# Third layer's side chains on fewer steps, with producer and consumer of one hand-over on the same step

## The diff under test

Some hand-overs between engines that took two steps of a chain now take one, and chains become shorter by that. The same instructions are issued; only the step, and with it the place in each engine's sequence, moves. In the S5 set-up (`s5c`) the powers are computed in two steps instead of three, and the six wide operations behind them in two steps instead of six. In the attention chains (`gla`, `diff`) ScalarE's copy of the normed head (`OS`) moves to the step in which VectorE writes it (`ob`), VectorE's rest moves one step up, and the scores (`SC`) move to the step in which ScalarE writes `KTM`. The chains of the gates (`g12`, `g0`, `gg`, `gl`) and of lambda lose a step or two in the same way.

```diff
@@ -60,4 +60,4 @@
     "tail": 8, "heads": 64, "eo": 1, "dt": 1, "dts": 9, "xv": 2, "zs": 2, "ssd": 21, "oo": 1, "nx": 4,
-    "s5c": 14, "u": 1, "al": 1, "gv": 1, "gq": 1, "gk": 1, "gr": 1, "dec": 7, "gla": 19, "lam": 5,
-    "dv": 1, "dq": 1, "diff": 16, "g12": 2, "gb": 1, "db": 1, "g0": 2, "gg": 2, "gl": 3, "s5": 207, "wo": 1,
+    "s5c": 8, "u": 1, "al": 1, "gv": 1, "gq": 1, "gk": 1, "gr": 1, "dec": 7, "gla": 18, "lam": 3,
+    "dv": 1, "dq": 1, "diff": 15, "g12": 1, "gb": 1, "db": 1, "g0": 1, "gg": 1, "gl": 2, "s5": 207, "wo": 1,
     "up": 8, "dn": 1,
@@ -848,3 +848,3 @@
             def lam(s):
-                if s == 2:
+                if s == 1:
                     b = take("side", "lam")
@@ -1191,3 +1191,3 @@
                     rsqrt(RS4, bank(bn, h)[:, 0:256], 256, (key + "rs", h), ("free", bn, h))
-                if s == 5:
+                if s == 4:
                     act.wait_ge(*at(key + "ob", h))
@@ -1196,3 +1196,3 @@
             def lam(s):
-                if s == 3:
+                if s == 1:
                     act.wait_ge(*at("lam"))
@@ -1234,3 +1234,3 @@
             def g12(n, c, s):
-                if s == 1 and c == 1:
+                if c == 1:
                     act.wait_ge(*at("sgr", n, 1))
@@ -1240,4 +1240,2 @@
             def g0(n, s):
-                if s == 0:
-                    return
                 act.wait_ge(*at("g0r", n))
@@ -1247,4 +1245,2 @@
             def gg(n, s):
-                if s:
-                    return
                 act.wait_ge(*at("tile", "gg", n))
@@ -1254,3 +1250,3 @@
             def gl(n, s):
-                if s == 1:
+                if s == 0:
                     act.wait_ge(*at("vb", n))
@@ -1667,4 +1663,4 @@
                     copy(PW[:, 1, 0, :], s1)
-                if s in (3, 4, 5):
-                    for l in ((1, 2), (3, 4), (5, 6, 7))[s - 3]:
+                if s in (3, 4):
+                    for l in ((1, 2, 3), (4, 5, 6, 7))[s - 3]:
                         c_, s_ = PW[:, 0, l - 1, :], PW[:, 1, l - 1, :]
@@ -1674,3 +1670,3 @@
                         stt(PW[:, 1, l, :], s_, 2.0, c_, MUL, MUL, ("pw",))
-                if s == 6:
+                if s == 5:
                     dve.wait_ge(*at("smg"))
@@ -1692,15 +1688,11 @@
                 frb, fib = [x.unsqueeze(2).to_broadcast([128, 32, 32]) for x in (fr_, fi_)]
-                if s == 8:
+                if s == 6:
                     dve.wait_ge(*at("c1"))
-                    tt(C1, CRR, frb, MUL)
-                if s == 9:
                     dve.wait_ge(*at("c2"))
+                    tt(C1, CRR, frb, MUL)
                     tt(C2, CIR, fib, MUL)
-                if s == 10:
                     tt(CR, C1, C2, SUB)
-                if s == 11:
+                if s == 7:
                     tt(C1, CRR, fib, MUL)
-                if s == 12:
                     tt(C2, CIR, frb, MUL)
-                if s == 13:
                     stt(CI, C1, -1.0, C2, MUL, SUB, ("cc",))
@@ -1740,3 +1732,3 @@
                     tt(GE2, k_, GE2, MUL, ("ge2", h))
-                if s == 4:
+                if s == 3:
                     dve.wait_ge(*at("ktm", h))
@@ -1778,3 +1770,3 @@
                     tt(LQ[:, 0:2], dl[:, :, 0], dl[:, :, 1], MUL, ("lq",))
-                if s == 4:
+                if s == 2:
                     dve.wait_ge(*at("lexp"))
@@ -1864,8 +1854,5 @@
             def g0(n, s):
-                if s == 0:
-                    evac(SG[:, 2 * (n % 2), :], 2, "g0", n, more=[("g0r", n)])
+                evac(SG[:, 2 * (n % 2), :], 2, "g0", n, more=[("g0r", n)])
 
             def gg(n, s):
-                if s == 0:
-                    return
                 dve.wait_ge(*at("ggs", n))
```

More of the change, by code:

```diff
@@ L1692, in s5c @@
                 frb, fib = [x.unsqueeze(2).to_broadcast([128, 32, 32]) for x in (fr_, fi_)]
-                if s == 8:
+                if s == 6:
                     dve.wait_ge(*at("c1"))
+                    dve.wait_ge(*at("c2"))
                     tt(C1, CRR, frb, MUL)
-                if s == 9:
-                    dve.wait_ge(*at("c2"))
                     tt(C2, CIR, fib, MUL)
-                if s == 10:
                     tt(CR, C1, C2, SUB)
-                if s == 11:
+                if s == 7:
                     tt(C1, CRR, fib, MUL)
-                if s == 12:
                     tt(C2, CIR, frb, MUL)
-                if s == 13:
                     stt(CI, C1, -1.0, C2, MUL, SUB, ("cc",))
```

## The program it belongs to

```python
proj = hn @ w_in[l]
(u_ssm, q_gla, k_gla, v_gla, r_gla, a_lr,
 q_diff, k_diff, v_diff, gates) = jnp.split(proj, split_points, axis=-1)
y_a = s5_branch(u_ssm, ...)        # complex scan, gelu, then value * sigmoid(gate)
y_b = gla_branch(q_gla, ...)       # chunks of 32, RMS norm, times silu(r), @ w_br
y_c = diff_attn_branch(q_diff, ...)  # softmax_1 - lam * softmax_2, RMS norm, @ w_br
g = jax.nn.sigmoid(gates).reshape(bsz, seq, N_BRANCH, D_MODEL)
merged = g[:, :, 0] * y_a + g[:, :, 1] * y_b + g[:, :, 2] * y_c
h = h + merged @ w_out[l]
```

## Where the time went without the edit

| | |
|---|---|
| median of 3 | 3161.08 us (3157.95 to 3164.91) |
| profiled execution | 3157.95 us, its span 3156.2 us |
| TensorE matmul busy | 3074.1 us (97%), 21726 matmuls |
| TensorE weight load busy | 2842.8 us (90%) |
| VectorE busy | 2307.6 us (73%) |
| ScalarE busy | 1841.5 us (58%), of it 156 table loads, 200.1 us |
| GpSimd busy | 534.1 us (17%) |
| granted TensorE clock, mean | 0.993 |

### Profiler output for the unedited kernel

The page is one execution under the profiler, slowest core; times in us unless marked ns, Lnnn a source line. Parts: engine busy times, 40 slices in busy tenths (PEclk is TensorE's granted clock), DMA queues, the critical chain, the costliest instruction groups (busy, mean ns, idle before and its releaser), DMA issues.

```text
span 3156.2 us, 53599 instructions
## 1 busy us (share of the span) xinstructions
PE 3074.1 (97%) x21726; PEld 2842.8 (90%) x21726; DVE 2307.6 (73%) x3156; ACT 1841.5 (58%) x2373; POOL 534.1 (17%) x640
## 2 busy tenths in 40 slices
PE   7999999999999999999999999999999999999997
PEld 6889998889999999888888889999998888888886
DVE  6655888657788877676866887876666888887544
ACT  5554788645766777554664554445445666666443
POOL 2000000000000000116735556750001000000000
PEclk9999999999999999999999999999999999999999
DMA  5445444556555566565433445556555555555554
GB/s 202 153 154 178 151 155 172 187 188 216 182 186 181 179 188 206 193 201 187 161 121 120 155 140 174 174 170 211 187 184 190 188 192 189 190 191 189 191 188 139
DMA packets 158473, 560.50 MB, mean 178 GB/s; under 512 B 17600, under 2 KB 25856, under 8 KB 157712
## 3 DMA queue, kind: packets, MB, share of 16 engines
q1 hardware_dynamic: 158224, 557.06, 53.0%
HBM read 550.64 MB, written 6.36 MB: 176 GB/s over the span
## 4 chain that ended last, share of the span: by engine, by line
PE 82%; DVE 9%; ACT 6%; issue 2%; POOL 1%; DMA 0%; SPq 0%; DVEq 0%; ACTq 0%; POOLq 0%
PE ps L566 81%; DVE WL L1342 2%; ACT WH L913 2%; ACT L903 2%; DVE XC L1316 0%; POOL PB L1942 0%; DVE XMC L1316 0%; DMA RAW<-in_w 0%; DVE XC L1332 0%; DVE BX L1305 0%; POOL PT L1942 0%; DVE BS L1305 0%; DVE IB L1305 0%; POOL TB L1942 0%; ACT RS L903 0%
## 5 line engine op out<-in xcount | busy, mean ns | idle before, releaser
L566 PE MATMUL ps<-XN,WH 128*128 128x256 f32 (+1 forms) x8864 | 1851.7, 302 | 27.0 <-DVE XN L1316 17.9
L913 ACT ACTIVATE WH<-RAW 128x1024 fp32r<-128x1024 f32 x1010 | 1064.8, 1057 | 1114.6 <-PE ps L566 1078.9
L1342 DVE TENSOR_TENSOR WL<-RAW,WH 128x1024 fp32r<-128x1024 f32 x1010 | 1262.3, 1257 | 482.0 <-ACT WH L913 474.1
L566 PEld LDWEIGHTS ps<-XN,WH 128*128 128x128 f32 x8864 | 1431.8, 192 | 104.0 <-DVE XN L1316 18.9
L566 PE MATMUL ps<-XN,WL 128*128 128x256 f32 x5120 | 1443.4, 282 | 0.0
L566 PEld LDWEIGHTS ps<-XN,WL 128*128 128x128 f32 x5120 | 979.4, 191 | 0.0
L566 PE MATMUL ps<-YS,WH 128*128 128x512 f32 (+1 forms) x1088 | 371.3, 388 | 7.3 <-DVE YS L1305 3.8
L566 PE MATMUL ps<-YS,WL 128*128 128x256 f32 x1056 | 296.4, 281 | 0.0
L1942 POOL TENSOR_TENSOR RSB<-RSB,SQ 128x256 f32<-128x256 f32 x75 | 76.3, 1017 | 1224.1 <-ACT SQ L903 1222.9
L566 PEld LDWEIGHTS ps<-YS,WH 128*128 128x128 f32 x1088 | 203.5, 189 | 52.0 <-DVE WL L1342 4.4
L566 PE MATMUL ps<-HS,WH 128*128 128x512 f32 x688 | 238.6, 392 | 0.0
(11 more groups left out here) (332 smaller groups left out, 3330.2 us busy)
## 6 DMA issues: line engine op xcount, KB each, us to landing
RAW<-in_w SPq DMA_DIRECT2D x1010, 512.0 KB, 3.3
CSB<-sums SPq DMA_DIRECT2D x64, 128.0 KB, 3.7
X<-scratch SPq DMA_DIRECT2D x2, 2048.0 KB, 8.1
X<-in_x SPq DMA_DIRECT2D x4, 512.0 KB, 7.9
X<-in_x SPq DMA_DIRECT2D x1, 2048.0 KB, 8.0
scratch<-X SPq DMA_DIRECT2D x1, 2048.0 KB, 8.6
scratch<-X SPq DMA_DIRECT2D x4, 512.0 KB, 5.4
out<-X SPq DMA_DIRECT2D x4, 512.0 KB, 2.6
```

The source lines that it names most:

```text
L566: return pe.e.matmul(dst, l, r, start=start, stop=stop, skip_group_check=True)
L913: act.e.activation(WH[:, w % NH, :], RAW[:, w % NB, :], ACT.Copy).then_inc(*act.one(("wh", w)))
L1342: dve.e.tensor_tensor(WL[:, w % NB, :], RAW[:, w % NB, :], WH[:, w % NH, :].bitcast(F32), SUB).then_inc(*dve.one(("wl", w)))
```

## Measured

Slower: a run takes 0.68% more time than it did.

The changed kernel takes 3180.9 us (median of four, 3180.4 to 3183.2) against 3159.5 us for the kernel before on the same chip. The ratio is 1.0068, with a 95% interval of 1.0056 to 1.0080: it is slower by 21 us.

A forecast was written before the change was run, and what follows sets the result against it. The prediction took TensorE to bound the kernel; nothing leaves the path that sets the end, and shifted stalls give or take 0 to 2 us, so 3161.1 us becomes about 3160 us, 8 times in 10 between 3152 and 3167 us.

The forecast's parts named there:

- the change issues the same instructions and TensorE's matmuls bound the kernel: In the 1050 us around the change, matmuls fill 1023.13 us, so better order of side work could return at most 26.9 us.
- weights are prepared three to four units ahead, so that nearly all is absorbed: Across the moved side work, that lead was expected to absorb nearly all new stalls, leaving 0 to 2 us either way.
- most of what moves has no consumer that TensorE waits for: In the moved VectorE and ScalarE work: TensorE's other waits, such as 4.1, 2.4 and 1.9 us, end on work not moved.
- VectorE's wait for ScalarE's masked copies doubles, to perhaps 6.4 us, and is absorbed: In the attention heads: VectorE's wait for KTM, 3.2 us in two of four heads, comes in all four, perhaps 6.4 us.
- waits cost only their own length: In the slower case, TensorE's doubled waits of 4.1 and 2.4 us plus VectorE's extra 3.2 us sum to 9.7 us.
- at worst, ScalarE held by the normed heads passes its delay on, for 3171 us: Strongest slower case: TensorE's waits on ScalarE double and VectorE's extra wait comes through, 9.7 us in all; slower had chance 0.16.
- the shorter gate chains and the normed heads neither win nor lose: Gate chains lie where matmuls fill 50.00 of 50.00 us; normed heads are needed only by much later branch projections; nothing gained.

## Afterwards

### Why the prediction was wrong

The prediction was no change, 3160 us with a range of 3152 to 3167 us; the kernel took 3180.9 us, 0.68% more than before. The main cause is that the merged steps hold up VectorE, which is in order, and that TensorE then stands waiting for what lies behind. Three places make it up: the S5 set-up, lambda's chain and the attention scores. With the S5 set-up alone put back on its old steps the ratio fell from 1.0068 to 1.0038, with lambda's chain alone put back it fell to 1.0045, with both to 1.0020, and with the attention scores put back too it was 1.0007 (0.9998 to 1.0016), not to be told from no change.

- **That the change issues the same instructions and TensorE's matmuls bound the kernel.** This held: 21726 matmuls in both, and VectorE's and ScalarE's busy times agree within 5 us. It did not follow that a new order can't cost: TensorE waited 42.4 us between 1200 and 2300 us where it had waited 26.6 us (the sums of its waits).
- **That weights are prepared three to four units ahead, so that nearly all is absorbed.** This is the step that failed. A lead of units is slack only if the engine that keeps it has time to spare. Around the S5 set-up VectorE was busy for 32.59 of 35.00 us before the change. The prediction gave the S5 set-up no term at all. It now does three operations of 1.23 us and more in one unit, twice, and TensorE waited 1.96 and 4.22 us for weight splits. Putting the set-up back gave 0.30%, about 9 us of 3160, by the medians the largest of the three parts. With only its six wide operations spread over a step each again, the waits for splits fell from 6.2 to 1.9 us, but the time by 0.13%; how the 0.30% divide between the wide operations and the merged powers isn't shown.
- **That most of what moves has no consumer that TensorE waits for.** Lambda's small matmul, which the prediction doesn't name, is such a consumer, and it moved itself. TensorE reached it one unit sooner, while its input, 0.6 us of work, stood in VectorE's queue behind the fourth head's states and its decayed queries and keys: 8.18 us of waiting, where TensorE before had a unit of matmuls to run and then waited 1.99 us for those queries and keys. With the input made units earlier and the matmul left where it was, that wait was gone, so it was VectorE's order that it waited for; the time fell by 0.14%. Putting lambda's chain back gave 0.23%, about 7 us. The Trainium skill, in "TensorE: Matmul & The Clock Gate" under "Architectural detail: the array is 16× 32×32, not 1× 128×128", calls the queues of ScalarE and VectorE strictly first in, first out. The trace agrees, in that the 0.6 us of lambda's input were done only behind the whole backlog.
- **That VectorE's wait for ScalarE's masked copies doubles, to perhaps 6.4 us, and is absorbed.** The direction was right; the size was 15.1 us in four heads, from 3.2 us in two. Seven copies of 0.37 us, 2.6 us a head, now lie inside the step, and in two of the heads, where VectorE waited 5.45 and 6.19 us, ScalarE itself first stood for TensorE ahead of them. It wasn't absorbed in full: with S5 set-up and lambda both back, the kernel was still 0.20% slower (0.11 to 0.29%), and putting the scores back as well left 0.07%. The intervals of these two runs overlap, so the 0.13% between them are a size, not a sharp one; VectorE's wait, 13.5 us with the scores early and 3.2 us with the scores back, is plain. The scores weren't put back alone.
- **That waits cost only their own length.** The prediction added waits up and had no term for the clock. In the profiled execution the span grew by 27.4 us, of which 16.1 us are idle and 11.3 us the same matmuls running longer: behind the two large waits the granted clock was 0.50, 1.2 GHz, from 1355 to 1361 us and from 1690 to 1699 us. By an estimate from busy time and granted clock these two stretches, with their ends, make 5.6 of the 11.3 us; the rest comes behind other waits, some of which both kernels have. The Trainium skill, in "TensorE: Matmul & The Clock Gate" under "What's actually happening", has a gate that sets TensorE's clock by how busy it has lately been. The trace agrees, in that both stretches begin in an idle one of 4.2 and 8.2 us.
- **That, at worst, ScalarE held by the normed heads passes its delay on, for 3171 us.** The side was right, the way was not: ScalarE's waits for the normed heads of the linear attention rose from 1.8 to 4.3 us, but TensorE's two waits for ScalarE that were to double, 4.1 and 2.4 us, stayed at 4.1 and 2.4 us.
- **That the shorter gate chains and the normed heads neither win nor lose.** This held: with only those left on the shorter chains the ratio was 1.0007 (0.9998 to 1.0016), and TensorE was busy for 50.00 of 50.00 us in the gate stretch before and after.

### What to carry to other kernels

Shortening a side chain buys nothing where its result isn't awaited, and it costs where the merged step makes an in-order engine do more in one unit than the main engine's unit takes, or stand still for another engine within the step: compare the feeding engine's busy share in that very stretch, not its lead in units or its mean. Before a small operation of the bottleneck engine is moved earlier, look at what stands ahead of its input in the producer's queue, not at how long the input takes. And count an idle stretch of TensorE at more than its length where its clock falls with it.

### What the runs showed of the hardware

That a wait of 4.2 us is followed by matmuls at half clock was more than expected: the 512-column matmul right behind it took 0.80 us in the timeline, and one a little later 0.63 us, instead of 0.39 us, and over the profiled execution the slower matmuls made 11.3 of 27.4 us. The same wait isn't always followed by the same clock: behind a wait of 2.44 us for ScalarE that both kernels have, the granted clock was 1.00 in the kernel before and 0.83 in the changed one. In the run with the S5 set-up back alone, in which the 8.2 us wait stood, the busy time was 3076.8 us, 2.7 us above that of the kernel before; so how much of a wait comes back as slower matmuls differs from run to run.
